# Moving the last pair of gate products into the fourth group's down products, and the token rows behind all token tiles

## The chip, the cores and the metric

The kernel runs on the 8 cores of one Trainium2 chip. The cores share no work at run time: core c computes the 128 output rows of its own tokens, and each core reads all weights from device memory for itself. On each core five engines run their own instruction streams and meet only through semaphores: PE (matrix products; PEld is its weight load), DVE (vector operations), ACT (activations, and copies with a scale), POOL (a second, slower vector engine) and SP, which here only starts transfers. The metric is the device time in microseconds of the slowest core, lower is better.

## The reference, cut to what matters

One layer. Three token mixers fill `mix`, which is projected and added to x; then comes the part that the change rearranges, a gated feed-forward network with a causal depthwise convolution of width 3 on the gate branch, and a last norm:

```python
h2 = rmsnorm(x, norm2_g[l])
val, gate = jnp.split(h2 @ ffn_up[l], 2, axis=-1)
gate = jax.nn.gelu(causal_dwconv(gate, ffn_dw_w[l], ffn_dw_b[l]), approximate=False)
x = x + (val * gate) @ ffn_down[l]
...
return rmsnorm(x, final_g)
```

There are 1024 tokens of 1024 channels, and the hidden width of the network is 2816, which is 22 tiles of 128. The first step of the layer is `rmsnorm(x, norm1_g)` times a weight matrix; the keys and values of all 1024 tokens come from it.

## The kernel before, in words

**Products in two parts.** Most products are made of three matmuls: each float32 operand is split into a rounded part (`_hi`, made by ACT) and the rest (`_lo`, made by DVE, or by POOL), and hi·hi + hi·lo + lo·hi is summed in PSUM. So no product can start before ACT and then DVE have gone over its operand.

**The start.** SP loads eight key-weight tiles `wk` and the transposed tokens as 16 tiles `x_raw` (each 128 channels by 512 tokens, in 6 buffers, so that tile n waits in `load_x` for the `x_low` of tile n-6; for the last two tiles POOL's `own_scaled` of an earlier tile counts too). Tiles 0 to 7 are the first half of the tokens, 8 to 15 the second. PE multiplies the first half tile by tile, and then, in the second half, goes through all eight tiles for its first block of columns (c = 0), so that it needs the next tile every three matmuls there. The tokens are needed once more, as they lie, for the sum of squares of the norm: eight loads `xn` of 512 KB, called token rows here (`load_rows`), which ACT squares after the last `x_hi`. From the first four, DVE makes the scale of the first half (`row_scale`, `diag`), which PE spreads over the partitions (`rstd_rows`, inside its block c = 2 of the second half) and DVE copies out (`rstd_row`). All these loads sit in SP's one queue, in the order of the program.

**The network.** The 22 hidden tiles are worked in six groups: groups 0 to 4 of four tiles, group 5 of two. For each group g there are

- two gate pairs (`gate_pair(2g)`, `gate_pair(2g+1)`: two tiles of gate products each, 32 weight loads and matmuls in the trace), then DVE's `gate_taps` (scale, then three taps) and ACT's `gelu`. Group 5 has one pair, `gate_pair(10)`;
- `val(g)`, the value products into one PSUM bank; ACT's `val_out` copies them out with a scale, PE turns them (`val_transposes`), DVE multiplies them with the gelu (`inner_out`, `inner`), ACT and DVE split the product (`inner_high`, `inner_lo`);
- the down products `down(f)`, six matmuls for each tile f. The down weights come in four buffers `down_raw`; ACT makes `down_hi`, DVE `down_lo` of the first three tiles of a group and POOL of the fourth. `load_down(f)` waits until tile f-4 has its `down_lo`, and `down_high(f)` until `down(f-4)` has run. Tiles 20 and 21 (group 5) use spare columns of `val_hi` and `val_lo` in their place, so the trace names these; both are handled by DVE, and their loads wait for the `down_lo` of tiles 16 and 17.

In step g of its loop PE does: transposes of group g, gate pair 2g+2, values of group g+1, gate pair 2g+3, down products of group g. In the last step (g = 4) the first pair is pair 10, there is no second, and the transposes of group 5 stand between the down products of tiles 17 and 18. After the loop come the down products of tiles 20 and 21, then the norm of the output. Before them ACT loads the table of the square root (`warm_up(ACT.Sqrt)`).

The orders are written out by hand for each engine, and each engine keeps strictly to its own. PE's order and ACT's and DVE's in the last step are what the change rewrites.

Of the kernel before, what the change touches and what calls it, by code (L numbers as in the profile page):

```python
# [87 lines left out]
def build(nc, io):  # L88
    out = io["out"]

    with ExitStack() as ctx:
# [243 lines left out]
        def _(sp):  # L335
# [32 lines left out]
            load("consts", 0, consts[:], io["consts"])  # L368
            for n in range(KT, 2 * KT):
                load_x(n)  # L370
                if n % 2 == 1:
                    load_rows((n - KT) // 2)
            for t in range(HT, TT):
                load_rows(t)
            load("vecs", 0, vecs[:], io["vecs"])
            sp.wait_ge(s["w_low"], KT)
# [135 lines left out]
        def _(pe):  # L512
# [290 lines left out]
            for g in range(NG - 1):  # L803
                if g > 0:
                    val_transposes(g)
                gate_pair(2 * g + 2)
                if g == 0:
                    val_transposes(0)
                val(g + 1)
                if g + 1 < NG - 1:  # L810
                    gate_pair(2 * g + 3)
                if g == 0:

                    for j in range(KT):
                        mm(bank[j // 4][:, (j % 4) * P:(j % 4 + 1) * P], x1T[:, j, HALO:], ident,
                           start=(j % 4 == 0), stop=False, is_transpose=True, skip_group_check=True)
                for f in group_tiles(g):
                    down(f)
                    if f == GRP * g + 1 and g == NG - 2:
                        val_transposes(NG - 1)  # L820

# [10 lines left out]
        def _(act):  # L832
# [179 lines left out]

            warm_up(ACT.Gelu)

            def down_high(g):
                for f in group_tiles(g):
                    act.wait_ge(dma["down"][f % 4], 16 * (f // 4 + 1))
                    if f < GRP:
                        act.wait_ge(s["x1_ready"], KT // 2)
                    elif f < GRP * (NG - 1):  # L1020
                        act.wait_ge(s["down_done"], f - GRP + 1)
                    else:
                        act.wait_ge(s["val_ready"], NG - 1)
                    A(down_part(0, f), quarters(down_raw[f % 4]), ACT.Copy).then_inc(s["down_high"], 1)  # L1024
# [26 lines left out]
            for g in range(NG - 1):  # L1051
                if g == 0:
                    down_high(g)
                    inner_high(g)
                else:
                    inner_high(g)
                    down_high(g)
                gelu(2 * g + 2)
                if g + 2 < NG:
                    val_out(g + 1)  # L1060
                    val_high(g + 2)
                    gelu(2 * g + 3)
                else:
                    down_high(g + 1)
                    val_out(g + 1)
            warm_up(ACT.Sqrt)
            inner_high(NG - 1)

# [15 lines left out]
        def _(dve):  # L1084
# [186 lines left out]
                        else:  # L1271
                            ins.then_inc(s["taps_done"], 1)

            def down_low(g):
                for f in group_tiles(g)[:DOWN_V]:
                    dve.wait_ge(s["down_high"], f + 1)
                    tt(down_part(1, f), quarters(down_raw[f % 4]), down_part(0, f).bitcast(F32),
                       ALU.subtract).then_inc(s["down_low_v"], 1)
# [17 lines left out]
            for g in range(NG - 1):  # L1296
                if g == 0:
                    down_low(g)
                    inner_out(g)
                else:  # L1300
                    inner_out(g)
                    down_low(g)
                gate_taps(2 * g + 2)
                if g + 2 < NG:
                    val_low(g + 2, (0, 1))
                    gate_taps(2 * g + 3)
                    val_low(g + 2, (2, 3))
                else:
                    down_low(g + 1)
            inner_out(NG - 1)  # L1310

            fg_0, fg_1 = fg[:, 0:BANK], fg[:, BANK:]
# [97 lines left out]
```

## Time and profile before

| | |
|---|---|
| median of 3 runs | 279.12 us (278.92 to 281.36) |
| profiled execution: its own time | 279.5 us |
| span of the slowest core in it (core 7) | 277.3 us |
| spans of the eight cores | 273.0 (core 3) to 277.3 us (cores 1 and 7) |
| busy, share of the span | PE 95%, PEld 82%, DVE 67%, ACT 51%, POOL 15% |
| moved from device memory | 58.49 MB, 213 GB/s over the span |

A span goes from a core's first instruction to its last; the execution's own time is the slowest core's span and 2.2 us around it. PE is busy nearly throughout, so the time is the sum of PE's work and of the few places where PE waits. A wait of another engine costs nothing by itself.

### The profile page before, as it was taken

The page shows a single profiled execution, that of the slowest core. Times are in us where ns is not written, and L with a number is a line of the kernel's source. Part 1 is how long each engine was busy: PE and PEld are TensorE (multiplying, and loading weights), DVE is VectorE, ACT ScalarE, POOL GpSimd, SP SyncE. Part 2 cuts the span into 40 slices and gives each one's busy share as a digit, 9 for nine tenths or more (in the row PEclk, how much of TensorE's full clock was granted, in tenths as well). Part 3 has the DMA queues.
Part 4 walks back from the last instruction along what each step waited for, and adds up shares of the span by engine and source line. Part 5 has one row for each costly group of instructions (what it writes and reads, how often), then busy time and mean ns, then how long its engine had stood idle before and what let it go on. Part 6 is the DMA issues. An engine that isn't in the chain of part 4 may idle for free. (4 is left out here: it accounts for less than half of the span.)

```text
span 277.3 us, 4206 instructions; the slowest of 8 cores (273.0 to 277.3 us)
## 1 busy us (share of the span) xinstructions
PE 264.1 (95%) x1658; PEld 228.2 (82%) x1658; DVE 187.1 (67%) x313; ACT 141.0 (51%) x224; POOL 41.5 (15%) x49
## 2 busy tenths in 40 slices
PE   8799979999999999999999999999999999999691
PEld 7588858899977887878899998988998898889570
DVE  0673424696799999964200679596997879877733
ACT  3664385726015757657610753745456535646333
POOL 1003320347080000000000030030040040210400
PEclk9999999999999999999999999999999999999978
DMA  5999999849011414220499799999999999370302
GB/s 103 298 260 299 303 296 330 307 127 359 14 54 34 156 61 151 78 76 0 151 322 328 212 307 363 331 340 312 302 323 333 289 354 344 119 281 4 151 0 76
DMA packets 18915, 59.29 MB, mean 214 GB/s; under 512 B 2000, under 2 KB 4432, under 8 KB 18256
## 3 DMA queue, kind: packets, MB, share of 16 engines
q1 hardware_dynamic: 18608, 58.75, 65.0%
q8 instruction: 13, 0.21, 0.3%
q10 hardware_dynamic: 288, 0.27, 0.3%
q14 instruction: 6, 0.05, 0.1%
HBM read 58.49 MB, written 0.52 MB: 213 GB/s over the span
## 5 line engine op out<-in xcount | busy, mean ns | idle before, releaser
L1231 DVE TENSOR_TENSOR val_lo<-val_raw,val_hi 128x1024 fp32r<-128x1024 f32 (+1 forms) x24 | 26.0, 1131 | 25.7 <-ACT val_hi L1000 25.7
L751 PE MATMUL psum<-x1g,gate_w 128*128 128x130 f32 x352 | 41.3, 275 | 0.0
L751 PEld LDWEIGHTS psum<-x1g,gate_w 128*128 128x128 f32 x352 | 40.5, 191 | 0.4
L524 PE MATMUL psum<-x_hi,w_hi 128*128 128x512 f32 x64 | 24.9, 396 | 3.3 <-DVE x_lo L1097 2.8
L507 POOL TENSOR_TENSOR down_lo<-down_raw_b,down_hi 128x1024 fp32r<-128x1024 f32 x5 | 13.8, 2759 | 83.0 <-ACT down_hi L1024 83.0
L518 PE MATMUL psum<-w_hi,x_hi 128*128 128x512 f32 x64 | 26.1, 408 | 0.0
L518 PE MATMUL psum<-w_hi,x_lo 128*128 128x512 f32 x64 | 25.1, 392 | 0.0
L518 PE MATMUL psum<-w_lo,x_hi 128*128 128x512 f32 x64 | 25.0, 390 | 0.0
L524 PE MATMUL psum<-x_lo,w_hi 128*128 128x512 f32 x64 | 25.0, 390 | 0.0
L524 PE MATMUL psum<-x_hi,w_lo 128*128 128x512 f32 x64 | 24.9, 389 | 0.0
L1000 ACT ACTIVATE val_hi<-val_raw 128x1024 fp32r<-128x1024 f32 (+1 forms) x24 | 21.6, 976 | 0.0
L1097 DVE SCALAR_TENSOR_TENSOR x_lo<-x_raw,gains,x_hi 128x512 fp32r<-128x512 f32 x16 | 12.3, 775 | 12.9 <-ACT x_hi L851 12.8
L1031 ACT ACTIVATE hidden<-hidden 128x256 f32<-128x256 f32 x11 | 4.6, 417 | 31.3 <-DVE hidden L1268 31.3
L1205 DVE TENSOR_TENSOR_SCAN keep<-keep 128x1024 f32<-128x1024 f32 (+1 forms) x9 | 20.3, 2255 | 0.0
L583 PEld LDWEIGHTS psum<-xog,own_w 128*128 128x128 f32 x160 | 20.0, 190 | 0.2
L583 PE MATMUL psum<-xog,own_w 128*128 128x160 f32 (+2 forms) x160 | 20.1, 287 | 0.0
L1163 DVE SCALAR_TENSOR_TENSOR acc<-conv_u,vecs,acc 128x130 f32<-128x130 f32 x58 | 19.3, 398 | 0.0
L518 PE MATMUL psum<-val_hi,x_hi 128*128 128x512 f32 (+1 forms) x48 | 18.5, 386 | 0.0
L851 ACT ACTIVATE x_hi<-x_raw,gains 128x512 fp32r<-128x512 f32 x16 | 11.5, 724 | 13.5 <-DMA x_raw<-in_xT 13.4
L518 PE MATMUL psum<-val_hi,x_lo 128*128 128x512 f32 (+1 forms) x48 | 18.0, 376 | 0.0
L518 PE MATMUL psum<-val_lo,x_hi 128*128 128x512 f32 (+1 forms) x48 | 18.0, 375 | 0.0
L524 PEld LDWEIGHTS psum<-x_hi,w_hi 128*128 128x128 f32 x64 | 11.9, 188 | 7.1 <-DVE x_lo L1097 2.4
(173 smaller groups left out, 532.1 us busy)
## 6 DMA issues: line engine op xcount, KB each, us to landing
gate_w<-in_gate_w SPq DMA_DIRECT2D x22, 512.0 KB, 13.8
val_raw<-in_val_w SPq DMA_DIRECT2D x5, 2048.0 KB, 13.0
down_raw_a<-in_down_w SPq DMA_DIRECT2D x12, 512.0 KB, 5.9
own_w<-in_own_w SPq DMA_DIRECT2D x10, 512.0 KB, 15.1
down_raw_b<-in_down_w SPq DMA_DIRECT2D x10, 512.0 KB, 6.6
x_raw<-in_xT SPq DMA_DIRECT2D x16, 256.0 KB, 9.2
wout<-in_wout SPq DMA_DIRECT2D x6, 512.0 KB, 13.7
wk_raw<-in_wk SPq DMA_DIRECT2D x8, 256.0 KB, 8.0
```

The costliest lines, as they stand in the source:

```text
L507: tt(down_part(1, f), quarters(down_raw[f % 4]), down_part(0, f).bitcast(F32), ALU.subtract).then_inc(s["down_low_p"], 1)
L518: ins = mm(dst, lhs[a], rhs[b], start=(first and n == 0), stop=(last and n == 2), **check)
L524: return mm(bank[PAIRS * h + c].rearrange("p (t n) -> p t n", n=P), (w_hi, w_lo)[a][:, k, c * P:(c + 1) * P], (x_hi, x_lo)[b][:, HT * h:HT ...
L583: ins = mm(bank[own_bank(j)][:, 0:TAIL - t0], own_w[:, j % OWN_SLOTS, k, :], xog[:, k, t0:], start=(k == 0), stop=(k == KT - 1))
L751: ins = mm(bank[4 + m % 2][:, i * 256:i * 256 + EXT], gate_w[:, (f + i) % TT, k, :], x1g[:, k, :], start=(k == 0 and i == 0), stop=(k == K ...
L851: A(x_hi[:, HT * h:HT * (h + 1), k, :], x_raw[:, n % X_SLOTS, :].rearrange("p (t n) -> p t n", n=P), ACT.Copy, scale=gains[:, 0, k:k + 1]) ...
L1000: A(val_hi[:, k, 0:n], val_raw[:, g % 2, k, 0:n], ACT.Copy).then_inc(s["val_high"], 1)
L1031: A(h, h, ACT.Gelu).then_inc(s["gelu_done"], 1)
L1097: stt(x_lo[:, tiles, k, :], x_raw[:, n % X_SLOTS, :].rearrange("p (t n) -> p t n", n=P), gains[:, 0, k:k + 1], x_hi[:, tiles, k, :].bitcas ...
L1163: ins = stt(total, rows, w, total, ALU.mult, ALU.add)
L1205: own.done(nc.vector.tensor_tensor_scan(back, back, back, 1.0, ALU.mult, ALU.bypass))
L1231: tt(val_lo[:, k, 0:n], val_raw[:, g % 2, k, 0:n], val_hi[:, k, 0:n].bitcast(F32), ALU.subtract).then_inc(s["val_low"], 1)
```

## The change: what it does

PE: gate pair 10 leaves the last step of the loop and is issued in the step before, after the first of the four down products of the fourth group (g = 3, tile 12). ACT and DVE: in the last step, pair 10's taps and gelu come first or nearly so, among the splits of the down weights of group 4; ACT copies out the values of group 5 before it splits the down weights of group 5. SP: the token rows, of which four stood between the token tiles of the second half, now all stand behind them.

```diff
@@ -368,9 +368,7 @@
             load("consts", 0, consts[:], io["consts"])
             for n in range(KT, 2 * KT):
                 load_x(n)
-                if n % 2 == 1:
-                    load_rows((n - KT) // 2)
-            for t in range(HT, TT):
+            for t in range(TT):
                 load_rows(t)
             load("vecs", 0, vecs[:], io["vecs"])
             sp.wait_ge(s["w_low"], KT)
@@ -803,7 +801,8 @@
             for g in range(NG - 1):
                 if g > 0:
                     val_transposes(g)
-                gate_pair(2 * g + 2)
+                if g + 1 < NG - 1:
+                    gate_pair(2 * g + 2)
                 if g == 0:
                     val_transposes(0)
                 val(g + 1)
@@ -816,6 +815,8 @@
                            start=(j % 4 == 0), stop=False, is_transpose=True, skip_group_check=True)
                 for f in group_tiles(g):
                     down(f)
+                    if f == GRP * g and g == NG - 3:
+                        gate_pair(2 * NG - 2)
                     if f == GRP * g + 1 and g == NG - 2:
                         val_transposes(NG - 1)
 
@@ -1012,8 +1013,8 @@
-            def down_high(g):
-                for f in group_tiles(g):
+            def down_high(g, tiles=slice(0, GRP)):
+                for f in group_tiles(g)[tiles]:
                     act.wait_ge(dma["down"][f % 4], 16 * (f // 4 + 1))
@@ -1052,17 +1053,21 @@
                 if g == 0:
                     down_high(g)
                     inner_high(g)
-                else:
+                elif g < NG - 2:
                     inner_high(g)
                     down_high(g)
-                gelu(2 * g + 2)
-                if g + 2 < NG:
+                else:
+                    down_high(g, slice(0, 2))
+                    gelu(2 * g + 2)
+                    inner_high(g)
+                    down_high(g, slice(2, GRP))
+                    val_out(g + 1)
+                    down_high(g + 1)
+                if g < NG - 2:
+                    gelu(2 * g + 2)
                     val_out(g + 1)
                     val_high(g + 2)
                     gelu(2 * g + 3)
-                else:
-                    down_high(g + 1)
-                    val_out(g + 1)
             warm_up(ACT.Sqrt)
             inner_high(NG - 1)
 
@@ -1271,8 +1276,8 @@
-            def down_low(g):
-                for f in group_tiles(g)[:DOWN_V]:
+            def down_low(g, tiles=slice(0, DOWN_V)):
+                for f in group_tiles(g)[tiles]:
                     dve.wait_ge(s["down_high"], f + 1)
@@ -1297,16 +1302,20 @@
                 if g == 0:
                     down_low(g)
                     inner_out(g)
-                else:
+                elif g < NG - 2:
                     inner_out(g)
                     down_low(g)
-                gate_taps(2 * g + 2)
-                if g + 2 < NG:
+                else:
+                    gate_taps(2 * g + 2)
+                    down_low(g, slice(0, 1))
+                    inner_out(g)
+                    down_low(g, slice(1, DOWN_V))
+                if g < NG - 2:
+                    gate_taps(2 * g + 2)
                     val_low(g + 2, (0, 1))
                     gate_taps(2 * g + 3)
                     val_low(g + 2, (2, 3))
-                else:
-                    down_low(g + 1)
+            down_low(NG - 1)
             inner_out(NG - 1)
```

DVE in the last step, before. `gate_rows` and `hidden` are the taps of pair 10, `down_lo` the rests of the down weights of tiles 16, 17 (buffers `a`) and 18, `val_lo` those of tiles 20 and 21:

```order
L1284 TENSOR_TENSOR inner<-psum,hidden 128x512
L1287 TENSOR_TENSOR inner_lo<-inner,inner_hi 128x512
L1277 TENSOR_TENSOR down_lo<-down_raw_a,down_hi 128x1024 x2
L1277 TENSOR_TENSOR down_lo<-down_raw_b,down_hi 128x1024
L1258 TENSOR_TENSOR gate_rows<-psum,rstd 128x260
L1265 TENSOR_SCALAR hidden<-gate_rows,vecs 128x128 x2
L1268 SCALAR_TENSOR_TENSOR hidden<-gate_rows,vecs,hidden 128x128 x4
L1277 TENSOR_TENSOR val_lo<-down_raw_a,val_hi 128x4x256 x2
L1284 TENSOR_TENSOR inner<-psum,hidden 128x256
L1287 TENSOR_TENSOR inner_lo<-inner,inner_hi 128x256
```

The same stretch after:

```order
L1263 TENSOR_TENSOR gate_rows<-psum,rstd 128x260
L1270 TENSOR_SCALAR hidden<-gate_rows,vecs 128x128 x2
L1273 SCALAR_TENSOR_TENSOR hidden<-gate_rows,vecs,hidden 128x128 x4
L1282 TENSOR_TENSOR down_lo<-down_raw_a,down_hi 128x1024
L1289 TENSOR_TENSOR inner<-psum,hidden 128x512
L1292 TENSOR_TENSOR inner_lo<-inner,inner_hi 128x512
L1282 TENSOR_TENSOR down_lo<-down_raw_a,down_hi 128x1024
L1282 TENSOR_TENSOR down_lo<-down_raw_b,down_hi 128x1024
L1282 TENSOR_TENSOR val_lo<-down_raw_a,val_hi 128x4x256 x2
L1289 TENSOR_TENSOR inner<-psum,hidden 128x256
L1292 TENSOR_TENSOR inner_lo<-inner,inner_hi 128x256
```

The taps of pair 10 moved ahead of everything, and the `down_lo` of tile 17 moved from ahead of them to behind `inner_lo`.

ACT in the last step, before. `hidden` is the gelu of pair 10, `val_hi` the down weights of tiles 20 and 21, `val_rows` the copy of the values of group 5:

```order
L1045 ACTIVATE inner_hi<-inner 128x512
L1024 ACTIVATE down_hi<-down_raw_a 128x1024 x2
L1024 ACTIVATE down_hi<-down_raw_b 128x1024 x2
L1031 ACTIVATE hidden<-hidden 128x256
L1024 ACTIVATE val_hi<-down_raw_a 128x4x256 x2
L1038 ACTIVATE val_rows<-psum,rstd_col 128x256
L838 ACT_TABLE_LOAD
L838 ACTIVATE warm<-eps 128x1
L1045 ACTIVATE inner_hi<-inner 128x256
```

And after:

```order
L1025 ACTIVATE down_hi<-down_raw_a 128x1024 x2
L1032 ACTIVATE hidden<-hidden 128x256
L1046 ACTIVATE inner_hi<-inner 128x512
L1025 ACTIVATE down_hi<-down_raw_b 128x1024 x2
L1039 ACTIVATE val_rows<-psum,rstd_col 128x256
L1025 ACTIVATE val_hi<-down_raw_a 128x4x256 x2
L839 ACT_TABLE_LOAD
L839 ACTIVATE warm<-eps 128x1
L1046 ACTIVATE inner_hi<-inner 128x256
```

The copy of the values moved ahead of the `val_hi` of tiles 20 and 21, so that these now stand right before the table load.

## Rows read from the trace of the kernel before

**Rows 1.** The page: busy share of the DMA engines in 40 slices, in tenths.

```profile
DMA  5999999849011414220499799999999999370302
```

**Rows 2.** Waits of PE on core 7: line, releaser, total us, times, longest.

```profile
PE psum L780 <- ACT val_rows L1038: 3.1, 1, 3.1
PE psum L524 <- DVE x_lo L1097: 2.8, 2, 1.6
```

**Rows 3.** Order of time, core 7, SP: start, us, what (the last two token tiles).

```profile
24.83 1.57 SPq L337 DMA_DIRECT2D x_raw<-in_xT  x2
```

**Rows 4.** Order of time, core 7, DVE and PE; in brackets idle before, and releaser.

```profile
35.70 1.64 DVE L1097 SCALAR_TENSOR_TENSOR x_lo<-x_raw,gains,x_hi 128x512 fp32r<-128x512 f32 x2 [2.19 <-ACT x_hi L851]
36.51 0.50 PE L524 MATMUL psum<-x_hi,w_hi 128*128 128x512 f32 x1 [1.57 <-DVE x_lo L1097]
```

**Rows 5.** The same on core 1, PE.

```profile
37.68 0.50 PE L524 MATMUL psum<-x_hi,w_hi 128*128 128x512 f32 x1 [1.09 <-DVE x_lo L1097]
```

**Rows 6.** Core 7: ACT squaring the fourth token rows, DVE copying the spread scale.

```profile
39.59 1.04 ACT L856 ACTIVATE xn_a<-xn_a 128x1024 f32<-128x1024 f32 x1
47.05 0.69 DVE L1133 COPY rstd_row<-psum 128x512 f32<-128x512 f32 x1 [3.27 <-PE psum L551]
```

**Rows 7.** Order of time, core 7, PE at the end.

```profile
251.63 3.74 PE L751 MATMUL psum<-x1g,gate_w 128*128 128x130 f32 x32
...
258.06 0.39 PE L518 MATMUL psum<-down_hi,inner_hi 128*128 128x512 f32 x1
...
264.06 0.44 PE L780 MATMUL psum<-consts,val_rows 128*128 128x128 f32 x2 [3.06 <-ACT val_rows L1038]
...
271.23 0.40 PE L518 MATMUL psum<-val_hi,inner_lo 128*128 128x512 f32 x1
```

**Rows 8.** The same on core 3.

```profile
261.29 0.44 PE L780 MATMUL psum<-consts,val_rows 128*128 128x128 f32 x2 [3.06 <-ACT val_rows L1038]
...
266.90 0.40 PE L518 MATMUL psum<-val_hi,inner_lo 128*128 128x512 f32 x1
```

**Rows 9.** Stretches of core 7: us, busy by engine, granted clock, DMA, GB/s.

```profile
36.00:40.00 4.00, 3.50 (x14) 2.66 (x15) 1.20 (x2) 4.00 (x8) 1.00 (x1) 1.00 1.01 302
265.60:268.60 3.00, 3.00 (x9) 2.32 (x8) 0.76 (x2) 0.37 (x1) 0.00 (x0) 0.50 0.00 0
```

**Rows 10.** A stretch of core 3, the same columns.

```profile
261.30:267.30 6.00, 6.00 (x26) 4.60 (x26) 2.76 (x6) 2.54 (x5) 0.00 (x0) 1.00 0.00 0
```

**Rows 11.** Core 7: loads of tiles 20, 21; landing of 21, of 16, 17, 20, 21.

```profile
255.42 1.47 SPq L337 DMA_DIRECT2D down_raw_a<-in_down_w  x2
DMA to landing us min/median/max: 4.0/4.0/4.0
DMA to landing us min/median/max: 3.8/4.6/5.4
```

**Rows 12.** Order of time, core 7, DVE, ACT and POOL at the end.

```profile
248.51 0.60 DVE L1265 TENSOR_SCALAR hidden<-gate_rows,vecs 128x128 f32<-128x128 f32 x2
...
253.22 0.69 DVE L1287 TENSOR_TENSOR inner_lo<-inner,inner_hi 128x512 fp32r<-128x512 f32 x1 [0.70 <-ACT inner_hi L1045]
254.17 2.36 DVE L1277 TENSOR_TENSOR down_lo<-down_raw_a,down_hi 128x1024 fp32r<-128x1024 f32 x2 [0.26 <-ACT down_hi L1024]
...
257.06 2.86 POOL L507 TENSOR_TENSOR down_lo<-down_raw_b,down_hi 128x1024 fp32r<-128x1024 f32 x1 [13.19 <-ACT down_hi L1024]
258.04 2.21 DVE L1265 TENSOR_SCALAR hidden<-gate_rows,vecs 128x128 f32<-128x128 f32 x2
...
261.66 1.99 ACT L1024 ACTIVATE val_hi<-down_raw_a 128x1024 fp32r<-128x1024 f32 x2
262.74 2.36 DVE L1277 TENSOR_TENSOR val_lo<-down_raw_a,val_hi 128x1024 fp32r<-128x1024 f32 x2 [1.43 <-ACT val_hi L1024]
264.03 1.28 ACT L838 ACT_TABLE_LOAD   x1
266.00 0.43 DVE L1287 TENSOR_TENSOR inner_lo<-inner,inner_hi 128x256 fp32r<-128x256 f32 x1 [0.57 <-ACT inner_hi L1045]
```

## The prediction

> **What bounds the kernel now.** I read first the list of waits, kept to PE, because PE is busy 95% of the span: only where PE stands still, or runs slowly, is there time to win. On core 7, one of the two slowest cores, two entries matter [rows 2]. PE waits 3.06 us, once, for ACT's copy of the last values, before the transposes of group 5; and 2.8 us, in two pieces, for `x_low` of token tiles. The larger piece, 1.57 us, lies in the second half of the tokens. Between it and the wait at the end the list names nothing for PE.
>
> Then I read both places in order of time. At the start, the last two token tiles get their `x_low` from 35.70 us on, and PE goes on at 36.51 with the first of them [rows 4]; core 1, just as slow, has a wait of 1.09 us there [rows 5]. At the end PE finishes the down products of tiles 16 and 17, stands from 261.00 to 264.06, and starts its last matmul at 271.23; the span ends 6.07 us later, a tail the change leaves alone [rows 7]. The wait costs more than itself: from 265.60 to 268.60 the granted clock is 0.50, the 1.2 GHz level, after the engine had done nothing for 3.06 us [rows 9]. Core 3 stood as long and kept 2.4 GHz [rows 8, 10]. From the transposes to the last matmul core 3 needs 5.61 us and core 7 needs 7.17 us, so the low clock costs 1.56 us [rows 7, 8].
>
> Why PE waits there: DVE takes up pair 10 only after the splits of tiles 16 to 18, and its two TENSOR_SCALAR then last 2.21 us beside POOL's 2.86 us piece, where the same two of pair 9 took 0.60 [rows 12]. ACT's gelu waits for these taps, the splits of tiles 20 and 21 follow (261.66 to 263.65), and the copy that PE wants stands behind them.
>
> **The token rows.** The change removes 2 MB of rows from between the token tiles; three of the four loads, 1.5 MB, stand ahead of the last pair of tiles. That pair is issued between 24.83 and 26.4 because its buffers come free then, which the change doesn't touch [rows 3]. It lands some ten us later, since the queue is long: the DMA engines are busy in nine tenths or more through this time [rows 1]. At 302 GB/s [rows 9] 1.57 MB are 5.2 us, so the last `x_low`, now over at 37.3, would end near 32.1, and PE, running three matmuls per tile, wants it at about 35.6. The 1.57 us go, on core 1 at least 1.09. The bounds are 0 and 1.57; I take 1.57 for core 7, since the queue needs to give back less than half of the 5.2 us.
>
> What is late next: the fourth token rows, from which the scale of the first half is made. DVE waited 3.27 us for PE there, and PE now comes 1.57 us earlier, so 1.7 us are left [rows 6]. ACT squared these rows from 39.59 on without having waited for them. The bytes ahead of them in the queue are the same as before, only their order differs, so they land no later than that as long as the queue doesn't run dry. SP can issue rows only after the last token tile, at 26.4; the tiles ahead of them are in flight until about 30 (32.1 less ACT's and DVE's pass over the last), which covers it. `vecs`, the own weights and the value weights stand behind in both orders. Cost: none.
>
> **Gate pair 10.** PE's work is the same, in another order. The pair lasts 3.50 us (251.63 to the values' start at 255.13) [rows 7]. Ahead of tiles 13 to 15, it pushes the transposes of group 4 back by 3.50 us, to end at 255.13, and the values and tile 16 start where they did, at 258.06. What the products of group 4 need must be there by then. PE ends it near 250.5. DVE still has the rest of pair 9's taps and two value splits behind the row at 248.51, and I put its start on pair 10 at 251.4, an estimate. With the 0.60 us that the two TENSOR_SCALAR took without POOL (POOL is idle then), 2.1 us for the whole, it is over near 253.6, and the `down_lo` of tile 16 (1.2 us each [rows 12]) near 254.8. Before, `inner_lo` ended at 253.91, 2.28 us after the transposes [rows 7, 12]; so now it ends at 257.41, 0.65 us ahead of the need. That cover is thin: with the 2.21 us of the other row instead of 0.60, it would be lost and all behind it late by about 1 us.
>
> ACT's splits of tiles 18 and 19 (1.0 us each) follow `inner_high` and end near 258.6. The copy of the values comes right after them, near 259.1, while PE wants the transposes at 260.84. POOL's piece for tile 19 (2.86 us from 258.6) ends at 261.4, PE needs it at 262.4. So the **wait of 3.06 us goes from its place**, and PE runs through tiles 18 and 19: 0.2 us for the transposes and 2.8 us for twelve matmuls (23 steps in 5.41 us on core 3 [rows 8]) bring it to 264.0.
>
> **What is late instead: tile 21.** Its load waits for the `down_lo` of tile 17, which ended at 256.5 and now stands behind `inner_lo`: 257.4 plus 1.2 makes 258.6. The load then takes 4.0 us (that of tile 20, 3.8; two others in this stretch up to 5.4 [rows 11]). I take 3.9, the row nearest to it with an empty queue, so it lands at 262.5. From there: ACT to DVE 1.08 us (261.66 to 262.74), DVE's split 1.2, then `inner`, `inner_high`, `inner_lo` with 0.45 each, which makes 266.1 [rows 12]. The table load of ACT, which stood beside DVE's splits, now stands between ACT's split of tile 21 and `inner_high`: 263.5 plus 1.28 plus 0.2 for the warming call is 265.0, ahead of `inner` at 265.2, so it costs nothing, with 0.2 us of cover. PE thus waits from 264.0 to 266.1, **2.1 us in the place of 3.06**, and only twelve matmuls come after it. Unslowed, the last begins 2.6 us later, at 268.7, against 271.23: 2.5 us won.
>
> Here the Trainium skill speaks against the change. Its page "ScalarE: Activation LUTs", section "What ACT_TABLE_LOAD costs", states 1283 ns for the load and with a drain some 2.66 us for each switch. The trace agrees on the load and shows no drain: `inner_lo` begins 0.69 us after the load's end, with the warming call and `inner_high` between [rows 12]. By the page's total `inner_high` would begin near 266.4 instead of 265.2, and the forecast would be 1.2 us higher (an estimate from that page).
>
> **The clock after the new wait.** 3.06 us of standing still lowered it on core 7 and not on core 3; 1.57 us at 36 us did not, the clock of 36 to 40 us is 1.00 [rows 9]. My 2.1 us lies between, and any one of the slow cores sets the time, so I count on a fall. Its price is at most the 1.56 us of before; half of that, 0.78, is the share of the matmuls that are left. I take the middle, 1.2.
>
> **The sum** on core 7: 277.3 - 1.57 - 2.5 + 1.2 = 274.4. With the 2.2 us around the span, 276.6. The profiled execution (279.5) lay 0.4 above the median, so the forecast for the median is **276.2**. Core 1 has the same sum within 0.5.
>
> **The rivals.**
> - *No low clock.* A wait of 2.1 us is nearer to the one of 1.57 than to that of 3.06. The last term falls away: 275.0.
> - *The load of tile 21 takes 5.4 us*, as the longest one in this stretch [rows 11]. The wait is 3.6 us and the fall costs the whole 1.56, so the end loses 0.56 where it won 1.3: 278.1. Against it: nothing else is in the queue then.
> - *The token rows come too late; slower.* If the queue runs dry while SP waits for buffers, the three loads of rows that filled it are paid behind the tiles: 5.2 us. ACT's squares start at 44.8, and PE, with 1.7 us of slack, waits 3.5 us for the scale; the start loses 1.9 instead of winning 1.57: 279.7, slower than 279.12. It decides where the fourth rows land after 41.3 us. Against it are the full DMA slices [rows 1].
> - *The table load binds.* It has 0.2 us of cover. If the switch lasted as two loads, 2.56 us, PE would wait 1.1 us longer: 277.3. No row shows such a switch. The skill's page named above would have it so.
> - *The wait of 3.06 us goes without a successor.* For that tile 21 would have to land by 260.5, as before; DVE's order, which is fixed, speaks against it. 2.1 us less and no fall: 272.9.
>
> **How the numbers follow.** Chances: forecast 0.52, no low clock 0.25, slow load 0.12, late rows 0.05, table 0.03, no successor 0.03. A change below 1%, 2.8 us, can't be told from none, so the border of faster is 276.3. The forecast lies on it, half on each side with its bounds (0.4 us either way from the price of the clock, 0.5 from the start); no low clock and no successor are faster: 0.26 + 0.28 = 0.54. Same: the other half, slow load, table and most of late rows, 0.43. Slower by over 1% is the far end of late rows, 0.03. The range leaves out the no-successor case, late rows and the edges of the others: 274.4 to 278.4. The likeliest case alone spans 275.4 to 277.0.
>
> **What would show it.** At the start PE should have no wait for `x_low` beyond the first tiles, and DVE a wait for PE of about 1.7 us before the spread scale. At the end the transposes of group 5 should follow tile 17 without a wait; a wait of about 2.1 us should stand before the down products of tile 20, ended by DVE's `inner_lo`, with SP's load of tile 21 issued some 6 us before PE goes on. The prediction is wrong if PE waits at tile 16 (the cover of 0.65 gone), at tile 19 (POOL), for the spread scale, or if the last wait is under 1 or over 3 us.

## The result, and the profile after

The changed kernel takes **276.08 us** (median of 4 runs, 275.89 to 276.36), the kernel before 279.37 in the same session (278.92 to 281.36, 4 runs): a ratio of 0.987, with an interval of 0.982 to 0.992. The forecast was 276.2. The sum behind it was not as good as the number: in the profiled execution one term was missing on the core that sets the time, and another was charged that came neither there nor on core 7. Executions in which cores of one die show a lower granted clock throughout took 5 to 14% longer and are left out of every ratio below.

The profiled execution took 275.89 us, 2.2 more than its span. The view of cores gives span and mean granted clock:

```profile
core 0: 273.7 us, clock 0.996
core 1: 272.6 us, clock 0.987
...
core 7: 272.4 us, clock 0.993
```

Core 7, on which the sum was made, fell from 277.3 to 272.4; the slowest here is core 0, which was at 275.2. It is not always core 0: in two of the other three executions it was core 6. The waits of its PE (line, releaser, total us, times, longest):

```profile
PE psum L516 <- DVE inner_lo L1292: 1.6, 1, 1.6
PE psum L581 <- issue: 1.5, 1, 1.5
PE psum L522 <- ACT x_hi L852: 1.4, 1, 1.4
...
PE psum L522 <- DVE x_lo L1102: 0.5, 1, 0.5
```

Beside [rows 2], the 3.1 us behind ACT's `val_rows` are gone, and the `x_lo` pieces too but for 0.5 (the waits for x here belong to the first tiles, before 30 us). In their place stand the forecast wait before tile 20 and one that the prediction does not have: 1.5 us at the own weights.

**The start, core 7** (order of time; answers to [rows 4] and [rows 6]):

```profile
31.17 0.75 DVE L1102 SCALAR_TENSOR_TENSOR x_lo<-x_raw,gains,x_hi 128x512 fp32r<-128x512 f32 x1 [0.24 <-ACT x_hi L852]
...
37.75 1.06 ACT L857 ACTIVATE xn_a<-xn_a 128x1024 f32<-128x1024 f32 x1 [0.73 <-DMA xn_a<-in_xn]
...
44.68 0.69 DVE L1138 COPY rstd_row<-psum 128x512 f32<-128x512 f32 x1 [2.73 <-PE psum L549]
```

The last `x_lo` ends at 31.9 (forecast 32.1), and PE has no wait there. ACT now waits for each of the first four token rows, but DVE still waits 2.73 us for PE at the scale. Core 0 has less slack there, 1.09 us.

**The start, core 0.** Stretches (us, busy by engine, granted clock, DMA share, GB/s); first the kernel before, then the changed one:

```profile
12.00:30.00 18.00, 18.00 (x81) 14.90 (x80) 10.43 (x15) 9.85 (x16) 4.32 (x7) 1.00 0.97 303
```

```profile
12.00:30.00 18.00, 18.00 (x81) 14.88 (x81) 12.13 (x17) 10.37 (x16) 5.90 (x7) 1.00 0.80 218
```

The DMA engines were full and now are busy for 0.80 of the time: SP waits for token buffers and has nothing else to issue (its waits for DVE's `x_lo`: total, times, longest; before, 7.6 us).

```profile
SPq L337 <- DVE x_lo L1102: 11.0, 9, 2.4
```

What lies behind the tiles comes later. The price is paid 30 us on, in the changed kernel, core 0, order of time:

```profile
59.25 0.63 ACT L847 ACTIVATE w_hi<-w_raw_c 128x512 fp32r<-128x512 f32 x1 [1.32 <-DMA w_raw_c<-in_wv]
...
59.91 0.69 DVE L1095 TENSOR_TENSOR w_lo<-w_raw_c,w_hi 128x512 fp32r<-128x512 f32 x1 [1.25 <-ACT w_hi L847]
60.52 0.68 DVE L1138 COPY rstd_row<-psum 128x512 f32<-128x512 f32 x1
...
61.30 2.91 PE L581 MATMUL psum<-xog,own_w 128*128 128x160 f32 x20 [1.47 <-issue]
```

ACT waits for the fifth value weight, DVE's `w_lo` waits for ACT, and in DVE's queue the second half's copy of the scale stands behind that `w_lo`. PE wants this copy before its fourth own weight. Before, the copy began 2.07 us earlier and PE ran on:

```profile
58.45 0.68 DVE L1133 COPY rstd_row<-psum 128x512 f32<-128x512 f32 x1
```

**The end, core 7** (order of time, all engines; answers to [rows 7], [rows 11] and [rows 12]):

```profile
252.14 4.45 SPq L337 DMA_DIRECT2D down_raw_a<-in_down_w  x2
254.41 0.69 DVE L1292 TENSOR_TENSOR inner_lo<-inner,inner_hi 128x512 fp32r<-128x512 f32 x1 [0.70 <-ACT inner_hi L1046]
255.67 0.40 PE L516 MATMUL psum<-down_hi,inner_hi 128*128 128x512 f32 x1
256.36 3.27 POOL L505 TENSOR_TENSOR down_lo<-down_raw_b,down_hi 128x1024 fp32r<-128x1024 f32 x1 [14.89 <-ACT down_hi L1025]
257.62 3.10 DVE L1282 TENSOR_TENSOR val_lo<-down_raw_a,val_hi 128x1024 fp32r<-128x1024 f32 x1 [0.24 <-ACT val_hi L1025]
258.45 0.38 PE L778 MATMUL psum<-consts,val_rows 128*128 128x128 f32 x2
260.00 1.06 ACT L1025 ACTIVATE val_hi<-down_raw_a 128x1024 fp32r<-128x1024 f32 x1 [2.42 <-DMA down_raw_a<-in_down_w]
261.08 1.28 ACT L839 ACT_TABLE_LOAD   x1
261.10 1.23 DVE L1282 TENSOR_TENSOR val_lo<-down_raw_a,val_hi 128x1024 fp32r<-128x1024 f32 x1 [0.38 <-ACT val_hi L1025]
262.37 0.20 ACT L839 ACTIVATE warm<-eps 128x1 f32<-128x1 f32 x1
262.74 0.42 ACT L1046 ACTIVATE inner_hi<-inner 128x256 fp32r<-128x256 f32 x1 [0.16 <-ACT warm L839]
263.67 0.50 PE L516 MATMUL psum<-val_hi,inner_hi 128*128 128x512 f32 x1 [2.04 <-DVE inner_lo L1292]
266.34 0.39 PE L516 MATMUL psum<-val_hi,inner_lo 128*128 128x512 f32 x1
```

The transposes of group 5 follow tile 17 at once, PE runs to the end of tile 19 and waits 2.04 us before tile 20 (1.6 to 2.0 on the eight cores). `inner_lo` of group 4 ends 0.57 us ahead of tile 16. Between first and last matmul of the end lie 2.67 us: full clock, where [rows 9] had the lower level. Only core 1 fell to it, behind a wait of 2.01 us (a stretch of it; the last columns are granted clock, DMA share and GB/s):

```profile
262.20:265.20 3.00, 2.97 (x7) 2.40 (x8) 0.32 (x1) 0.01 (x1) 0.00 (x0) 0.51 0.00 0
```

### The profile page after: what moved, and what is told of

Read it like the earlier page. It is cut to its first block, busy times and chain, and to the rows that moved or that the text cites. A ratio compares the mean times of both kernels' runs of the same rounds, so it can differ in the third digit from the quotient of the medians.

```text
span 273.7 us, 4206 instructions; the slowest of 8 cores (271.0 to 273.7 us)
## 1 busy us (share of the span) xinstructions
PE 261.9 (96%) x1658; PEld 226.8 (83%) x1658; DVE 186.5 (68%) x313; ACT 142.1 (52%) x224; POOL 42.7 (16%) x49
## 4 chain that ended last, share of the span: by engine, by line
PE 84%; DVE 6%; DMA 3%; ACT 3%; issue 2%; SPq 0%; ACTq 0%; DVEq 0%
PE psum L516 34%; PE psum L522 15%; PE psum L749 12%; PE psum L581 7%; PE psum L720 5%; PE psum L639 3%; PE psum L680 3%; DMA x_raw<-in_xT 3%; PE psum L613 2%; DVE val_lo L1236 2%; DVE down_lo L1282 2%; DVE val_lo L1282 1%; PE psum L778 1%; PE psum L625 1%; ACT down_hi L1025 1%
## 5 line engine op out<-in xcount | busy, mean ns | idle before, releaser
L516 PE MATMUL psum<-down_hi,inner_hi 128*128 128x512 f32 x40 | 16.3, 408 | 0.1
```

The source lines that it names most:

```text
L516: ins = mm(dst, lhs[a], rhs[b], start=(first and n == 0), stop=(last and n == 2), **check)
```

## Experiments

They ran in three groups, each with the kernel before on the same chip (medians 282.1, 282.7 and 282.7 us). "Ratio" is to that kernel; differences in us between runs are those of ratios times 282. Each ratio is uncertain by 0.002 to 0.004, so differences under about 1.3 us between two of the trials can't be told from none.

**Each half alone.** The end without the rows:

```
             for n in range(KT, 2 * KT):
                 load_x(n)
-            for t in range(TT):
+                if n % 2 == 1:
+                    load_rows((n - KT) // 2)
+            for t in range(HT, TT):
                 load_rows(t)
```

> Only the last gate pair and the DVE and ACT orders change; the token rows stay between the token tiles. My theory (both halves pay): PE's wait before the last transposes goes, one of 1.6 to 2.0 us stands before tile 20, the low clock falls on one core in eight or none, so the end gives 1.2 us (with a fall) to 2.9 us (without), while the waits for x_low near 36 us stay: 276.5 to 278.2 us. Rival A (the end alone made the gain): 276.1, as the whole change. Rival B (the rows alone made it): 279.4, as before.

Measured: ratio 0.990 (0.987 to 0.993). The 3.06 us are gone on all cores, the wait before tile 20 is 1.6 to 2.4, and the waits for x stay, 1.9 us the longest `x_lo` piece.

The rows without the end: the kernel before, with the loop of the changed one (the diff above the other way round).

> Only the token rows move behind the token tiles; PE, DVE and ACT keep the order of before. My theory: no wait for x_low near 36 us on any core (1.1 to 1.7 us less on the slow cores), but a new wait of up to 1.5 us at 61 us on one or two cores, where the value weights land late; the wait of 3.06 us and the low clock at the end stay: 277.9 to 279.0 us. Rival A (the end alone made the gain): 279.4 or more. Rival B (the rows alone): 276.1.

Measured: ratio 0.996 (0.994 to 0.999). No `x_lo` wait is left near 36 us, the 3.06 us stand on all cores, and four cores have waits at the own weights, 0.4 to 2.5 us; at most 1.5 us, on one or two cores, had been expected. On three of them PE also waits 0.2 to 0.4 us for the spread scale. Core 1:

```profile
PE psum L778 <- ACT val_rows L1036: 3.1, 1, 3.1
PE psum L581 <- issue: 2.1, 1, 2.1
```

So the end is worth 2.9 us and the rows 1.1; together 1.4%, which is what both give. The edit of the rows makes the own weight wait; the edit of the end has no part in it.

**The changed kernel beside others.** Its yardstick on the second chip:

> The changed kernel as it stands, beside the three that follow and the kernel before, as the yardstick for them. Expected ratio to the kernel before 0.985 to 0.990 and 276 to 278 us. Theory (a matmul wait that moved): the wait before tile 20 is 1.6 to 2.0 us on every core, and 0.5 to 1.5 us before the fourth own weight stands on those cores whose DMA share in 12 to 30 us is under 0.88. Rival (that wait is an accident of one execution): no own weight wait on any core this time.

Measured: ratio 0.985 (0.982 to 0.989). Own weight waits on four cores (1.3 to 1.9 us), so they are no accident; their DMA shares in 12 to 30 us are 0.80 to 0.89, those of the others 0.88 to 0.95. The line drawn at 0.88 does not quite fit, and in other runs with this order of loads the share alone does not sort the cores: with tile 17 first (below), core 0 has 0.94 and a wait of 1.0 us.

The wait before tile 20 is 1.7 to 1.9 us on six cores and 2.2 and 2.5 on cores 4 and 7, more than expected. On these two the granted clock falls behind it, and core 4 is the slowest of this execution (276.7 us): its twelve matmuls of tiles 20 and 21 start over 3.86 us instead of 2.67. Core 4, a stretch of them (clock 0.54):

```profile
267.30:270.30 3.00, 3.00 (x9) 2.19 (x8) 0.75 (x2) 0.69 (x2) 0.00 (x0) 0.54 0.00 0
```

**What holds the copy.** DVE copies the scale ahead of the last two value weights:

```
-            for k in range(KT, KT + W_SLOTS):
+            for k in range(KT, KT + W_RING):
                 w_low(k)
             keys_out(1, ROW_BANK)
+            for k in range(KT + W_RING, KT + W_SLOTS):
+                w_low(k)
```

> The changed kernel, with DVE's copy of the second scale row (and the second half's key scaling) put ahead of the rests of the last two value-weight tiles of the first five. If PE's wait at 61 us on cores 0 and 3 (1.5 and 0.6 us) is that copy, queued on DVE behind weights that land late: the wait goes, the slowest core gains 1.0 to 1.5 us, 274.8 to 275.3 us. Rival (PE waits for its own weights' load there): the wait stays, 275.9 to 276.4 us.

Measured: ratio 0.980 (0.978 to 0.982). The own weight wait is gone on all cores. Core 0:

```profile
58.11 0.69 DVE L1138 COPY rstd_row<-psum 128x512 f32<-128x512 f32 x1 [0.46 <-PE psum L549]
...
61.24 0.68 DVE L1095 TENSOR_TENSOR w_lo<-w_raw_b,w_hi 128x512 fp32r<-128x512 f32 x1
```

The copy waits for PE now, and the late weights fall behind it. This shows that the queue order on DVE turned late weights into a wait of PE.

**What makes the weights late.** Two of the four rows go back between the tiles:

```
             for n in range(KT, 2 * KT):
                 load_x(n)
-            for t in range(TT):
+                if n in (KT + 1, KT + 3):
+                    load_rows((n - KT) // 2)
+            for t in range(2, TT):
                 load_rows(t)
```

> The changed kernel with the first two token rows back at their old places, behind the tenth and twelfth token tile, and the others behind all tiles. Theory (behind the tiles SyncE waits for free buffers and the transfer engines run dry, and what is loaded after comes later by that much): DMA share in 12 to 30 us rises by 0.03 to 0.1 on the driest cores, the wait for the value weights and the own weight wait go (under 0.3 us), and x_lo waits of 0.3 to 1 us come back near 36 us at most; 0 to 1 us faster than the changed kernel. Rival (rows and tiles share one bandwidth, so each row between pushes the tiles behind it): x_lo waits of 1 to 1.5 us come back on most cores, as with four rows, and the time is 0.3 to 1 us longer than the changed kernel.

Measured: ratio 0.980 (0.976 to 0.983), 1.6 us better than the changed kernel, more than expected. No core has an own weight wait, and no piece of an `x_lo` wait is over 1.0 us. Core 0, 12 to 30 us:

```profile
12.00:30.00 18.00, 18.00 (x81) 14.89 (x80) 10.66 (x15) 10.27 (x15) 3.60 (x5) 1.00 0.92 269
```

The share is 0.92 to 1.00 on the eight cores. The rival of one shared bandwidth falls: these two rows go out in time that was idle.

**What sets the wait before tile 20.** The prediction put it on the load of tile 21, held by tile 17's low part. That part goes ahead of the inner product:

```
-                    down_low(g, slice(0, 1))
+                    down_low(g, slice(0, 2))
                     inner_out(g)
-                    down_low(g, slice(1, DOWN_V))
+                    down_low(g, slice(2, DOWN_V))
```

> The changed kernel, with the rest of tile 17's down weights made before the inner product of group 4 instead of behind it. If the load of tile 21, held back by that rest, makes the new wait before tile 20: SP issues it near 255 instead of 258 us, and the wait shrinks from 1.6 to 2.0 us to under 0.5: 274.2 to 274.8 us. Rival (ACT's table load and its place before the last inner_high set the wait, not the load): the wait stays over 1.3 us and the time at 275.7 to 276.4.

Measured: ratio 0.985 (0.981 to 0.989). The load goes out some 3 us earlier against PE's need, yet the wait only shrinks to 0.9 to 1.0 us on all cores; less than 0.5 was expected. By the ratio no gain over the changed kernel can be told; its interval is wide enough for the 0.7 us. Core 0:

```profile
253.29 1.46 SPq L337 DMA_DIRECT2D down_raw_a<-in_down_w  x2
257.64 2.50 POOL L505 TENSOR_TENSOR down_lo<-down_raw_b,down_hi 128x1024 fp32r<-128x1024 f32 x1 [15.04 <-ACT down_hi L1025]
258.90 2.32 DVE L1282 TENSOR_TENSOR val_lo<-down_raw_a,val_hi 128x1024 fp32r<-128x1024 f32 x1 [1.03 <-ACT val_hi L1025]
262.78 0.42 ACT L1046 ACTIVATE inner_hi<-inner 128x256 fp32r<-128x256 f32 x1 [0.97 <-ACT warm L839]
263.70 0.50 PE L516 MATMUL psum<-val_hi,inner_hi 128*128 128x512 f32 x1 [0.95 <-DVE inner_lo L1292]
```

ACT is past its table load: the warming call, which the row names, was over at 261.81, and what came last is DVE's `inner`, over at 262.70. DVE's first `val_lo` takes 2.32 us; tile 21's, of the same shape, 1.21. It ends 1.1 us after POOL's piece, whenever it began, and the 3.10 us row on core 7 above does the same (259.63 and 260.72). So beside the load there is a second chain, through DVE beside POOL; the two meet where DVE takes up tile 21, which needs ACT's split of that tile. In the changed kernel, core 0:

```profile
259.31 3.10 DVE L1282 TENSOR_TENSOR val_lo<-down_raw_a,val_hi 128x1024 fp32r<-128x1024 f32 x1 [0.24 <-ACT val_hi L1025]
261.31 1.06 ACT L1025 ACTIVATE val_hi<-down_raw_a 128x1024 fp32r<-128x1024 f32 x1 [2.03 <-DMA down_raw_a<-in_down_w]
```

DVE's tile 20 is over at 262.41, ACT's split of tile 21 at 262.37. On core 7 ACT's is the later one, by 0.34 us (261.06 against 260.72), and so, by 0.3, on cores 1 and 3; on the other five the two lie within 0.2 us. So the load alone set at most 0.4 us of the wait in this execution (0.8 in a second one, on core 7). The 0.7 us that this trial gains on core 0 are not the load's either: the same edit moves DVE's part of tile 18, which POOL's piece waits behind, from 4.25 to 4.88 us ahead of the moment at which PE is ready for tile 20, and all of that chain moves with it.

Both trials of DVE's order together:

> The changed kernel with both trials of DVE's order together: the low part of tile 17 ahead of the fourth group's inner product, and the second copy of the key scales ahead of the last two value weights. Theory (the two places lie one after the other on the matmul chain, so their gains add): wait before tile 20 0.9 to 1.0 us, no own weight wait, together 0.7 us at the end and 0 to 1.5 us at the start less than the changed kernel: 274.5 to 276 us, ratio to the changed kernel 0.993 to 0.998. Rival (the slowest core is set by when the tokens arrive, so the start gives nothing): 0.7 us less and no more, ratio 0.9975.

Measured: ratio 0.978 (0.975 to 0.981), 2.1 us under the changed kernel. No own weight wait, 0.8 to 1.0 us before tile 20: each wait is as in the trial of it alone. That the times add up too is not shown: the step from 0.980, for the other copy order alone, is too small to tell.

**DVE beside POOL.** On top of that, DVE makes the low part of tile 19, and POOL has nothing there:

```
-            if n < DOWN_V:
-                eng.wait_ge(s["down_low_v"], DOWN_V * g + n + 1)
+            if n < DOWN_V or g == NG - 2:
+                eng.wait_ge(s["down_low_v"], DOWN_V * g + n + 1 + (g == NG - 1))
...
-            for g in range(NG):
+            for g in range(NG - 2):
                 for f in group_tiles(g)[DOWN_V:]:
...
-                    down_low(g, slice(2, DOWN_V))
+                    down_low(g, slice(2, GRP))
```

> As the run with both trials of DVE's order, and VectorE makes the low part of tile 19 too, so that GpSimd has nothing in the fourth group. Theory (GpSimd's low part of 2.5 to 3.3 us and DVE's next one don't run together: DVE's row of 2.3 us beside it, 1.2 us alone, holds 1.1 us of waiting): DVE does 1.2 us more and loses 1.1 us of waiting, every row of a low part is 1.2 us, the first low part of the last group ends no later, and the wait before tile 20 falls from 0.9 to between 0 and 0.4 us if tile 19's part fits where DVE was idle (1.0 us): ratio to the kernel before 0.974 to 0.978. Rival (the two engines run side by side and the long row has another cause): DVE's queue grows by 1.2 us, the long row stays at 2.3 us and the wait grows to 1.1 to 2.1 us: ratio 0.978 to 0.982.

Measured: ratio 0.973 (0.971 to 0.976), the lowest, level with the run that puts all together (below). Core 0, DVE:

```profile
256.72 2.36 DVE L1284 TENSOR_TENSOR down_lo<-down_raw_b,down_hi 128x1024 fp32r<-128x1024 f32 x2 [0.26 <-ACT down_hi L1025]
259.00 2.35 DVE L1284 TENSOR_TENSOR val_lo<-down_raw_a,val_hi 128x1024 fp32r<-128x1024 f32 x2
```

Four low parts take 4.63 us (256.72 to 261.35), where three took 5.71 beside POOL (256.65 to 262.36 in the run with tile 17 first). DVE does more work and is done sooner: tile 20's part is back at 1.2 us, and tile 19's fills the 1.03 us in which DVE stood idle there. The wait before tile 20 is 0.2 us or less on six cores and 0.4 and 0.7 on two; the 0.7, on core 1, is now the load, which took 5.4 us. The rival, that the engines run side by side, falls.

Another way to the same wait, on top of both trials of DVE's order: `inner` of group 5 ahead of tile 21's parts on ACT and DVE, the table load behind them, and PE waiting for each of the two tiles on its own.

```
-            down_low(NG - 1)
-            inner_out(NG - 1)
+            down_low(NG - 1, slice(0, 1))
+            inner_out(NG - 1)
+            down_low(NG - 1, slice(1, DOWN_V))
...
-                    down_high(g + 1)
+                    down_high(g + 1, slice(0, 1))
+                    inner_high(g + 1)
+                    down_high(g + 1, slice(1, GRP))
...
-            inner_high(NG - 1)
...
-            wait_down_low(pe, FT - 1)
             for h in range(2):
                 for f in group_tiles(NG - 1):
+                    if h == 0:
+                        wait_down_low(pe, f)
```

> As the run before, and the last group's inner product, its rounding and its low part ahead of tile 21's low part, the square root table behind them, and each of the last two tiles waits for its own low part. Theory (behind the load, DVE's queue sets the wait before tile 20: its first low part of the last group takes 2.3 to 3.1 us beside GpSimd's low part of tile 19 and 1.2 us alone): the wait before tile 20 falls from 1.0 to 0 to 0.3 us, up to 0.4 us may come back before tile 21, and the table load is off the path; 0.4 to 0.9 us faster than the run before. Rival 1 (the load of tile 21 sets it): a wait of 0.7 us or more stands before tile 21 instead and nothing is gained. Rival 2 (the table load sets it): tile 20 starts early too, but then the load of the table delays the first square behind the last matmul by up to 1.3 us.

Measured: ratio 0.976 (0.973 to 0.979), 0.6 us under the run without, which the intervals can't tell from nothing. Tile 20 no longer waits; tile 21 does, 0.8 us on every core. Core 0:

```profile
260.47 0.42 ACT L1047 ACTIVATE inner_hi<-inner 128x256 fp32r<-128x256 f32 x1 [2.72 <-DVE inner L1293]
260.80 1.04 ACT L1026 ACTIVATE val_hi<-down_raw_a 128x1024 fp32r<-128x1024 f32 x1
```

It has the mark of the first rival and not its cause: ACT stood idle for 2.72 us in front of `inner_hi`, with tile 21's high part queued behind it. The order was badly chosen, and the load is not the cause.

All of it, with two rows between the tiles instead of the other copy order, and the table load behind `inner_hi`:

```
-            warm_up(ACT.Sqrt)
             inner_high(NG - 1)
+            warm_up(ACT.Sqrt)
```

> The changed kernel with the first two token rows between the tiles, the low part of tile 17 ahead of the fourth group's inner product, tile 19's low part on VectorE, and the square root table behind the last inner part. Theory (the places add): no wait over 0.4 us before tile 20, none before the own weights, wait near 36 us under 1.5 us: ratio to the kernel before 0.971 to 0.977, the fastest of all. Rival (the table behind the last inner part delays the first square at the end, or the rows between cost as much as they give): ratio 0.977 to 0.980.

Measured: ratio 0.973 (0.970 to 0.976). PE waits neither before tile 20 (0.2 us on one core) nor at the own weights, but the time is that of the run with tile 19 on DVE: the two cures of the start are worth the same (0.980 each, alone), and the table's place shows no gain. What is left at the start is waiting for the first tokens (`x_hi`, up to 3.0 us on core 4, the slowest, where the granted clock is 0.50 from 9 to 15 us, right behind that wait).

**The clock.** The wait is made longer: DVE makes tile 21's low part twice.

```
-            down_low(NG - 1)
+            down_low(NG - 1, slice(0, 1))
+            dve.wait_ge(s["down_high"], FT)
+            own.done(tt(down_part(1, FT - 1), quarters(down_raw[(FT - 1) % 4]), down_part(0, FT - 1).bitcast(F32),
+                        ALU.subtract))
+            down_low(NG - 1, slice(1, DOWN_V))
             inner_out(NG - 1)
```

> The changed kernel with the low part of tile 21 made twice by VectorE, 1.2 us more ahead of the last inner product. Theory (the granted clock falls behind a wait of some 3 us and not behind 1.6 to 2 us, so the changed kernel escaped the slow steps that the prediction charged with 1.2 us): the wait before tile 20 is 2.8 to 3.4 us, the granted clock behind it is at the lower level on most cores as before the change, and the time is 2.0 to 2.8 us above the changed kernel: ratio to the kernel before 0.992 to 0.996. Rival (the clock has nothing to do with the length of this wait): the cores with the lower level stay one or two of eight, and the time is 1.2 to 1.4 us above the changed kernel: ratio 0.989 to 0.991.

Measured: ratio 0.993 (0.991 to 0.996). The time is as the theory has it, 2.3 us more; its mechanism is not. The wait is 2.8 to 3.6 us on all cores, the lower clock on two only. Core 2 has it, core 5 does not, and both have the longest span, 278.9. The time is no clean test here, since five cores also waited 1.3 to 4.1 us at the own weights (core 2 2.3, core 5 4.1). The two cores at tile 20:

```profile
267.72 0.79 PE L516 MATMUL psum<-val_hi,inner_hi 128*128 128x512 f32 x1 [2.82 <-DVE inner_lo L1292]
268.31 0.63 PE L516 MATMUL psum<-val_lo,inner_hi 128*128 128x512 f32 x1
```

```profile
270.08 0.50 PE L516 MATMUL psum<-val_hi,inner_hi 128*128 128x512 f32 x1 [2.92 <-DVE inner_lo L1292]
270.42 0.39 PE L516 MATMUL psum<-val_lo,inner_hi 128*128 128x512 f32 x1
```

Steps are 0.43 us apart on core 2 and 0.23 on core 5. The verdict on the theory is against it: in this one profile a wait as long as before the change does not bring the lower clock back on most cores.

## Why the prediction was right in its number, and where its steps failed

**The start term, -1.57.** Right for the piece it removes: no wait near 36 us, last `x_lo` within 0.2 us of the forecast. Wrong in the next sentence, "`vecs`, the own weights and the value weights stand behind in both orders. Cost: none." It rested on the queue not running dry. It does, to 0.80 on core 0; the copy of the scale, held by the late value weights, costs PE 1.47 us there. Core 0 had next to no wait near 36 us to lose (0.4), so it begins tile 16 1.47 us later than before (257.36, 255.89) and gains by the end alone. The rival of late rows had the right cause and looked for the price at the first scale only, where the slack held in this execution (2.73 us on core 7, 1.09 on core 0); in the rows alone PE did wait there, 0.2 to 0.4 us on three cores. On its own the edit is worth 1.1 us, not 1.57.

**The end: gate pair and cover.** Right: the cover at tile 16 is 0.57 us (forecast 0.65), the transposes don't wait, nothing waits at tile 19.

**The new wait, 2.1.** Measured 2.04 on core 7, 1.65 on core 0. On core 7 the chain forecast is there: the load, held by tile 17's low part, took about 3.7 us (260.00 less the issue at 256.3), not 3.9, and from its landing to PE's next matmul pass 3.67 us, for 3.6 in the forecast. But the load is not the single cause that it was taken for. "DVE's split 1.2" holds for tile 21, while tile 20's takes 3.1 beside POOL. The prediction had seen POOL slow DVE [rows 12] and left it out for these rows. Through tile 20's part alone core 7 would still have waited some 1.7 us (an estimate: 2.04 less the 0.38 us for which DVE stood idle before tile 21), as core 0 did, where the load took 3.3. With the load 3 us earlier, 0.95 us of waiting stayed on core 0, and went when POOL had no piece there; POOL's piece taken out with the load left late was not run. For DVE's row beside POOL the Trainium skill has a rule, on its page "SBUF — State Buffer", in the section "Who interferes with whom": a VectorE instruction with two inputs in SBUF contends with a GpSimd instruction that reads SBUF, over a port pair that only one of them holds at a time. The traces agree: rows of 2.32 and 3.10 us beside POOL, 1.2 us without.

**The low clock, +1.2.** The term that failed in the result's profile: neither core 7 nor core 0 had it; core 1 did, at a price of 1.6 us (matmuls of tiles 20 and 21 in 4.63 us, 3.06 on others), and was not the slowest. It is not a term that never comes: in the changed kernel's second profile two of eight cores had it, and there it cost the slowest, core 4, 1.2 us, the price forecast. Where the time was set in the three executions without a trace, the record doesn't say. What decides it stays open. At the end of the kernel, behind waits up to 1.94 us none of 19 cores fell (the two profiles of the changed kernel and that of the end alone). Behind 2.0 to 3.6 us (the rest of these, the kernel before, the rows alone and the longer wait) 17 of 29 did, and among the 16 cores with the very same 3.06 us, 11. Elsewhere it goes the other way too: the clock fell behind 1.84 us at 37 us (the end alone, core 2) and not behind 3.25 us at 9 us (the changed kernel's second profile, core 6). Length alone does not tell it.

**The table load.** Its cover of 0.2 us was 0.09 (the warming call over at 262.57, DVE's `inner` at 262.66), and it cost nothing. From its start to `inner_hi` pass 1.66 us (261.08 to 262.74), warming call included; the page "ScalarE: Activation LUTs" of the Trainium skill, in "What ACT_TABLE_LOAD costs", has 2.66 with a drain. The trace shows none, and in the two runs that moved the load no change of the time can be put down to it.

**The sum.** For core 7 it gave a span of 274.4, and 272.4 was measured: 1.2 us of the difference are the clock, the other 0.8 lie at the start, where tile 16 began 2.39 us earlier (258.06, 255.67), not 1.57. The time is that of core 0, which lost 1.47 at the own weights. That these errors cancel is luck; 276.2 was right by its terms on neither core. "No low clock" (275.0) was the truer case for the end in this profile, not in the second one.

## What to carry to other kernels

When loads are moved out of the way of others, look at what the queue does while its issuer waits for buffers: fillers that look like an obstacle may have been using idle time, and the bill may come far from the edit, where an in-order engine has something urgent behind the late data. Where a wait is forecast, work out every chain that ends in it: where two end nearly together, curing one alone gives little. And cost a row by what runs beside it, not by its mean.

## What was not expected of the hardware

- One low part on VectorE beside GpSimd's: 2.3 to 3.1 us instead of 1.2. GpSimd's own lasts 3.3 us, and 2.5 in the run with tile 17 first; counted from the end of VectorE's row of tile 18 both are 2.3. Taking GpSimd's piece over made VectorE finish four parts 1.1 us sooner than three, of whose time 1.03 us was idle.
- The granted clock after a wait of one length differs between cores of one execution: with 3.06 us, 7 of 8 cores fell in the kernel before and 4 of 8 with the rows alone.
- The 512 KB loads of tiles 20 and 21, issued 4.1 to 4.6 us apart, landed in 3.1 to 4.2 us (two profiles of the changed kernel); of two issued 1.1 us apart, the later took 4.0 to 4.5 us in the kernel before and up to 5.4 in the run with tile 19 on DVE.
